# The up matrices of a mixture of experts on a second DMA queue

### Which function is being tuned?

```python
def reference(...):
    mod = silu(c) @ w_ada + b_ada                      # six vectors of 2048
    a = rms_norm(h, g_mix_pre) * (1 + sc1) + sh1
    mix = token_mixer(a, ..., w_in, ..., w_out)        # attention and spatial gating
    h = h + gt1 * rms_norm(mix, g_mix_post)
    f = rms_norm(h, g_ffn_pre) * (1 + sc2) + sh2
    y = hier_moe(f, ..., w_gate, w_up, w_down)
    return h + gt2 * rms_norm(y, g_ffn_post)

def hier_moe(f, ...):                                  # 256 tokens, 4 groups of 4 experts
    # one group for each token, then the best 2 experts of it: comb[t, g, e]
    for g in range(4):
        h_gate = einsum('td,edf->etf', t, w_gate[g])   # D = 2048, F = 1024
        h_up = einsum('td,edf->etf', t, w_up[g])
        hid = silu(h_gate) * h_up * comb[:, g].T[:, :, None]
        y = y + einsum('etf,efd->td', hid, w_down[g])
    return y
```

### What does the change do?

Of each expert's 12 pieces, the four up pieces (q = 1, 3, 5, 7; slots 1, 3, 5 and again 1) are issued by GpSimd. SyncE issues the eight others, still in their order. Up pieces raise semaphores of their own, `up_in`, one for each of the slots 1, 3 and 5, and TensorE waits for those. The waits for free slots are the same, each now on the engine that issues the piece. GpSimd has to pass its other work first: it issues the up pieces of expert 0 in slots 1, 3 and 5 ahead of clearing T, the fourth behind it, and those of the other experts in a loop.

```diff
--- before.py
+++ after.py
@@ -166,6 +166,7 @@
             "x_in", "small_in", "vec_in", "c_in", "gain_in", "x2_in"))
         landed = [sem(f"landed{s}") for s in range(SLOTS)]
         slot_free = [sem(f"slot_free{s}") for s in range(SLOTS)]
+        up_in = [sem(f"up_in{s}") for s in (1, 3, 5)]
         chunk_in = [sem(f"chunk_in{s}") for s in range(2)]
         bias_in, gainrow_in = sem("bias_in"), sem("gainrow_in")
         constants = sem("constants")
@@ -238,6 +239,30 @@
 
         block = ctx.enter_context(nc.Block())
 
+        def load_slot(eng, i, e, q):
+            s = q % SLOTS
+            eng.wait_ge(slot_free[s], i * 2 + (FREED[s] + q // SLOTS))
+            if q == 5:
+                eng.wait_ge(w_done, TT * (WIN + WOUT))
+            if q < 8:
+                w = gate_d if q % 2 == 0 else up_d
+                src, dst = w[:, bass.ds(e, 1), 4 * (q // 2):4 * (q // 2) + 4, :], ada_slot(s)
+            else:
+                src, dst = down_d[:, bass.ds(e, 1), 2 * (q - 8):2 * (q - 8) + 2, :], down_slot(s)
+            eng.dma_start(dst.unsqueeze(1), src).then_inc(up_in[s // 2] if q in UP else landed[s], 16)
+
+        UP = (1, 3, 5, 7)
+
+        def wait_landed(pe, i, q):
+
+            s = q % SLOTS
+            if q in UP:
+                per = 2 if s == 1 else 1
+                pe.wait_ge(up_in[s // 2], i * (16 * per) + 16 * (q // SLOTS + 1))
+            else:
+                per = 1 if s in (3, 5) else 2
+                pe.wait_ge(landed[s], i * (16 * per) + 16 * (USED[s] + (1 if per == 1 else q // SLOTS + 1)))
+
 
         @block.sync
         def _(sp):
@@ -264,16 +289,8 @@
 
             def load_expert(i, e):
                 for q in range(12):
-                    s = q % SLOTS
-                    sp.wait_ge(slot_free[s], i * 2 + (FREED[s] + q // SLOTS))
-                    if q == 5:
-                        sp.wait_ge(w_done, TT * (WIN + WOUT))
-                    if q < 8:
-                        w = gate_d if q % 2 == 0 else up_d
-                        src, dst = w[:, bass.ds(e, 1), 4 * (q // 2):4 * (q // 2) + 4, :], ada_slot(s)
-                    else:
-                        src, dst = down_d[:, bass.ds(e, 1), 2 * (q - 8):2 * (q - 8) + 2, :], down_slot(s)
-                    sp.dma_start(dst.unsqueeze(1), src).then_inc(landed[s], 16)
+                    if q not in UP:
+                        load_slot(sp, i, e, q)
 
             sp.wait_ge(chunk_in[1], 16 * (WIN + WOUT))
             with sp.Fori(0, E) as i:
@@ -350,10 +367,23 @@
                            allow_small_or_imprecise_dtypes=True)
             nc.gpsimd.iota(items_f[0:1, 96:103], pattern=[[1, 7]], base=1, channel_multiplier=0,
                            allow_small_or_imprecise_dtypes=True).then_inc(constants, 1)
+            def load_up(i, e):
+                for q in UP:
+                    load_slot(pool, i, e, q)
+
+            for q in UP[:3]:
+                load_slot(pool, 0, 0, q)
             pool.wait_ge(logits_done, 1)
             nc.gpsimd.memset(T[:], 0.0).then_inc(y_clear, 1)
+            load_slot(pool, 0, 0, UP[3])
+            with pool.Fori(1, E) as i:
+                load_up(i, i)
             pool.wait_ge(list_ready, 1)
             n_extra = pool.value_load(items[0:1, 0:1], min_val=0, max_val=MAX_EXTRA)
+            with pool.If(n_extra > 0):
+                with pool.Fori(0, n_extra) as j:
+                    e = pool.value_load(items[0:1, bass.ds(j + 1, 1)], min_val=0, max_val=E - 1)
+                    load_up(j + E, e)
             pool.wait_ge(summed, n_extra * 8 + (8 * E + 5))
             nc.gpsimd.tensor_tensor(y_gained[:, 0, :], Y[:, 0, :], Gt[:, 1, :], ALU.mult).then_inc(gained, 1)
 
@@ -1303,7 +1333,7 @@
                             gather(g, u, width)
                     if m == 0 and q % 2 == 0:
                         pe.wait_ge(xT_ready, g * 8 + (2 * n + 2))
-                    pe.wait_ge(landed[s], i * 32 + 16 * (USED[s] + q // SLOTS + 1))
+                    wait_landed(pe, i, q)
                     for j in range(4):
                         k = 4 * n + j
                         for h in range(2):
```

### What did one profiled run look like?

One profiled execution on the slowest core, in us unless ns is written; L12 is line 12 of the kernel. 1 busy time (PEld: TensorE's weight loads), 2 busy tenths in 40 slices (PEclk: granted clock), 3 DMA queues, 4 the chain that ended last, 5 costly groups with the idle time before them and its releaser, 6 DMA issues.

```text
span 1529.6 us, 12809 instructions
## 1 busy us (share of the span) xinstructions
PE 1344.7 (88%) x5150; PEld 514.0 (34%) x5150; DVE 402.5 (26%) x724; ACT 153.2 (10%) x263; POOL 35.3 (2%) x70
## 2 busy tenths in 40 slices
PE   0649999998999799998899998889999989999885
PEld 0104445544444542222243222243322224322221
DVE  0217465667761601111102101101111010211113
ACT  1001002221110310000020000011000002000001
POOL 1000000000001000000000000000000000000001
PEclk9878999999899799999999999999999999999996
DMA  8997999885786689999999999999999999999992
GB/s 294 386 403 281 348 375 367 326 319 223 272 313 231 264 326 368 416 413 412 416 410 415 415 410 416 413 411 416 365 416 414 411 415 412 413 416 409 415 414 116
DMA packets 130465, 561.12 MB, mean 367 GB/s; under 512 B 9612, under 2 KB 10708, under 8 KB 113512
## 3 DMA queue, kind: packets, MB, share of 16 engines
q1 hardware_dynamic: 111816, 508.66, 82.8%
q0 software_dynamic: 11888, 48.24, 8.4%
q10 hardware_dynamic: 6704, 3.38, 0.8%
HBM read 558.12 MB, written 2.10 MB: 366 GB/s over the span
## 4 chain that ended last, share of the span: by engine, by line
PE 63%; DMA 23%; SPq 6%; DVE 3%; ACTq 2%; issue 2%; ACT 1%; DVEq 0%
PE ps L1310 20%; PE ps L1110 18%; DMA ring<-in_w_up 9%; PE ps L1338 9%; DMA ring<-in_w_down 7%; PE ps L1281 6%; SPq L276 5%; DMA ring<-in_w_ada 4%; PE ps L1267 4%; DMA ring<-in_w_in 2%; PE ps L1079 2%; PE ps L1098 1%; PE ps L1092 1%; ACTq L373 1%; ACTq L374 1%
## 5 line engine op out<-in xcount | busy, mean ns | idle before, releaser
L1310 PE MATMUL ps<-ring,X 128*64 128x512 f32 x2048 | 463.8, 597 | 27.2 <-DMA ring<-in_w_gate 13.4
L1110 PE MATMUL ps<-ring,T 128*128 128x512 f32 x704 | 303.9, 593 | 2.4 <-DVE Z L742 1.3
L1338 PE MATMUL ps<-ring,bias_rows 128*64 128x512 f32 x1024 | 237.6, 620 | 18.9 <-DVE bias_rows L1009 10.7
L1310 PEld LDWEIGHTS ps<-ring,X 128*64 128x64 f32 x2048 | 137.8, 136 | 335.9 <-issue 273.0
L988 DVE TENSOR_TENSOR T<-T,ps 128x512 f32<-128x512 f32 x128 | 87.7, 687 | 618.7 <-PE ps L1281 618.7
L1110 PEld LDWEIGHTS ps<-ring,T 128*128 128x128 f32 x704 | 133.4, 190 | 170.2 <-issue 165.5
L1281 PE MATMUL ps<-gain_rows,Z 64*128 64x512 f32 x256 | 145.4, 673 | 5.7 <-DVE T L988 4.4
L1338 PEld LDWEIGHTS ps<-ring,bias_rows 128*64 128x64 f32 x1024 | 73.5, 142 | 172.8 <-issue 139.2
L678 DVE SCALAR_TENSOR_TENSOR ring<-ring,vec_cols 128x1024 f32<-128x1024 f32 x77 | 98.9, 1285 | 2.8
L1079 PE MATMUL ps<-ring,c_wide 128*32 128x512 f32 x320 | 49.7, 765 | 35.5 <-DMA ring<-in_w_ada 29.1
L1281 PEld LDWEIGHTS ps<-gain_rows,Z 64*128 64x128 f32 x256 | 40.7, 195 | 105.3 <-issue 88.0
(11 more groups left out here) (215 smaller groups left out, 486.4 us busy)
## 6 DMA issues: line engine op xcount, KB each, us to landing
ring<-in_w_gate SPq DMA_DIRECT2D x64, 2048.0 KB, 22.2
ring<-in_w_up SPq DMA_DIRECT2D x64, 2048.0 KB, 23.4
ring<-in_w_down SPq DMA_DIRECT2D x64, 2048.0 KB, 23.3
ring<-in_w_ada SPq DMA_DIRECT2D x48, 2048.0 KB, 16.7
ring<-in_w_in POOLq DMA_DIRECT2D x14, 2048.0 KB, 15.4
ring<-in_w_out POOLq DMA_DIRECT2D x8, 2048.0 KB, 8.6
X<-in_x ACTq DMA_DIRECT2D x1, 2048.0 KB, 12.5
Z<-in_x POOLq DMA_DIRECT2D x1, 2048.0 KB, 13.4
```

What stands on the lines that cost most here:

```text
L1110: ins = M.matmul(ps[:, W0B + t, :], T[:, kk, P * t:P * t + P], chunk_slot(4 + half)[:, k, :], start=(kk == 0), stop=(kk == KC - 1))
L1310: ins = M.matmul(ps[64 * h:64 * h + 64, q % 2, :], xT[:, k, BLK * m:BLK * m + BLK], ada_slot(s)[:, j, CH * h:CH * h + CH], start=(k == 0), ...
L1338: ins = M.matmul(ps[64 * h:64 * h + 64, 5 + cc, :], w, down_slot(s)[:, j, 1024 * h + CH * cc:1024 * h + CH * cc + CH], start=(k == 0), sto ...
```

### How long did it take before?

| | us |
|---|---|
| median of 3 executions | 1530.45 |
| the three executions | 1526.79, 1537.78, 1530.45 |
| span of the profiled execution | 1529.6 |
| TensorE busy | 1344.7 (88%) |
| VectorE busy | 402.5 (26%) |
| ScalarE busy | 153.2 (10%) |
| GpSimd busy | 35.3 (2%) |
| 561.12 MB moved | mean 367 GB/s |

### What was predicted before the run?

The prediction took the kernel to be bound by its transfers where the change acts. It added 6 us for dearer bytes to 1530 us, giving 1536 us, 8 times in 10 between 1522 and 1562.

### Faster or slower?

The kernel now needs 1.7% more time.

| | before | after |
|---|---|---|
| median, us | 1532.01 (4 executions) | 1558.51 (4 executions) |
| lowest to highest, us | 1526.79 to 1537.78 | 1548.77 to 1562.04 |
| span of the profiled execution, us | 1529.6 | 1556.6 |
| its own time, us | not recorded | 1558.18 |
| TensorE busy, us | 1344.7 | 1367.7 |

The ratio of the times, after over before, is 1.0172, with a 95% interval of 1.0127 to 1.0217: 1.7% slower, 26.5 us between the medians (some 20 to 33 us by the interval).

What follows compares the result with a forecast made beforehand.

Steps and rivals of the forecast that it cites:

- within 1%: Whole kernel: the time after the change stays within 1% of the time before; chance 0.59.
- the transfers bound the expert stage: Expert stage: the DMA engines are full at 404 to 413 GB/s; TensorE is busy 181 to 186 of each 200 us.
- a fuller queue could win at most 14 us: Expert stage: 390 MB need 944 us at 413 GB/s, of 958 us that pass; at most about 14 us to win.
- issuing from GpSimd is off the path: GpSimd's queue: issuing costs 0.88 us per piece on an idle engine, so it adds nothing to the path.
- 6 us for a dearer byte on two queues: Expert stage: with both queues at work, bytes cost 1% more during two thirds of 944 us, giving +6 us.
- strongest way to a clearly slower end: Whole expert stage: two queues hold 402 GB/s, so 390 MB take 970 us instead of 944, giving 1556 us.
- TensorE's reserve of 7% and the full slots absorb most of the landing out of order: Expert stage: pieces landing out of TensorE's reading order make it wait, but some 7% reserve and full slots absorb most.

### Why was the prediction right in its range and wrong in its cause?

The prediction was 1536 us, between 1522 and 1562, with "within 1%" as the likeliest case. The median of 1558.51 us lies in the range, but the kernel got 1.7% slower, which had been given 0.32. The main cause is none of the terms that the prediction added up: at the start of three of the four groups of experts TensorE came so late that the DMA engines ran out of free slots, and the 9.5 MB that they didn't move there are 23 us at 413 GB/s.

**That the transfers bound the expert stage, and that a fuller queue could win at most 14 us: right.** The DMA engines were idle for only 9.7 us of the stage before, and nothing was won.

**That issuing from GpSimd is off the path, as the engine is idle: right in the main.** An issue takes it 0.74 us. With all twelve pieces of each expert on its queue the kernel took 1536.7 us against 1531.3, and the order of landing was the old one.

**The term of the sum, 6 us for a dearer byte on two queues: wrong.** From 850 to 1000 us both kernels moved 414 GB/s. The 397 to 408 GB/s that the prediction read ahead of the experts had another cause (the shorter rows of those pieces are a guess that no run tried). Its strongest way to a clearly slower end, 402 GB/s through the whole stage and so 1556 us, came out near the time by luck: that rate was not there. The upper part of the range rested on it, so that the measured time lies in the range is luck too.

**That TensorE's reserve of 7% and the full slots absorb most of the landing out of order: this step failed, and it is the main cause.** TensorE was busy for some 93% of the expert stage. But this mean says little, as the gather adds 15.7 us (a fourth of the 62.7 us that its matmuls are busy) to the first expert of each group. By an estimate such an expert has some 72 us of work (93% of 61 us, and the gather), while its twelve pieces take 61 us at 413 GB/s. TensorE falls behind there, and the DMA engines live on the pieces that are still to land.

With one queue, TensorE follows the landings with waits of about 0.4 us, and a piece is under way for 22 to 23 us. On two queues GpSimd's, with a third of the bytes, is served out of turn: an up piece lands 17.1 us after its issue, a gate piece 24.2 us. TensorE stands for up to 7.5 us (2.3 before) at an expert's first gate piece and then finds the following pieces landed, so fewer are still to land. Its clock is at the lower of its two levels, 1.2 GHz instead of 2.4 GHz, more often: at 1220 us, behind a wait of 6.60 us, 16 matmuls took 5.86 us instead of 3.65, and over the stage the clock takes 49.5 us instead of 18.7 (1 less the granted clock, summed).

At the start of a group it comes late, all six slots are full, and the DMA engines stop. Before the change they moved 414, 368 and 413 GB/s around the starts of the second, third and fourth group, after it 373, 304 and 331. In the rest of the stage both kernels moved the same. These three starts are the 23 us by which the transfers end later; the end of the kernel lies another 4 us further from it, at 36 us instead of 32, as TensorE is late there too.

By the Trainium skill (DMA: Bandwidth & Descriptors, Queues, rings and completion order), each DMA engine takes turns between the queues that have work for it, a packet from each. The landing times of 17.1 and 24.2 us agree with it.

The Trainium skill (DMA: Bandwidth & Descriptors, SWDGE vs HWDGE vs iDMA) calls SyncE's path, whose descriptors come from hardware, faster to set up than GpSimd's, where software writes them. The run with everything on GpSimd's queue took 5 us more, so this can't be the 26 us; whether it is the 5 us, no run shows.

These runs stand behind the cause:

- With the order back, by one queue instead of two (GpSimd's alone), the loss is 5.4 us, and the DMA engines are idle for 10.4 us of the expert stage, against 9.7 us before the change and 28.0 us after it.
- With a quarter of the gate and up products left out, which makes TensorE some 100 us less busy, two queues take 1524.9 us and one takes 1519.3 us. The long waits and the low clock are still in that trace; of the loss of 26.5 us, 5.6 are left.
- With half of the gather left out, which takes work from the first expert of each group alone, two queues take 1534.0 us and one takes 1521.7 us, and the idle time on two queues is down to 10.7 us. Of the 26.5 us, 14.2 go with this work, and 10.5 of the 12.3 us that are left still lie at the three group starts.

What stays open is how the loss splits between the smaller stock of transfers under way and the slower clock. Both matter at a group's start. The clock: of these three starts, it fell in the kernel before at the third group's alone, and only there did the engines run dry. The stock: with half of the gather left out, both kernels had a mean clock of 0.90 from 1050 to 1100 us, and one queue moved 411 GB/s there, two queues 390; and two queues with an even split moved 355 GB/s at the third group's start at full clock.

The mean clock of a whole execution explains the smaller part. Over the 34 executions of the kernel before whose clock is recorded (0.945 to 0.962, 1526.3 to 1537.8 us), a clock lower by 0.01 went with some 4.6 us more, by a fitted line. The four executions after the change have clocks of 0.938 to 0.948. By this estimate that is about 5 of the 26.5 us. At 0.948 the changed kernel took 1548.8 us, the kernel before 1530.4 to 1535.5. TensorE's busy time doesn't settle it: it grew by 23.0 us with the change, but with a quarter of the products left out it grew by 24.4 us from one queue to two, and the time by 5.6 us only.

By the Trainium skill (TensorE: Matmul & The Clock Gate, HAM oscillation), waits for transfers bring the array's clock to half and the work behind them starts slowly; the 5.86 us behind the wait of 6.60 us agree. No run held the clock up with the up pieces alone on the second queue.

Open as well is why an even split between the two queues still took 1546.5 us, 15.1 us more than the kernel before. There pieces landed 21.5 to 22.8 us after their issue whatever their kind, and the mean clocks were those of the kernel before (0.946 to 0.958). TensorE's longest wait was 3.8 us, but the one trace is of the fastest execution, at 1537.3 us. So the uneven share of the queues is at most a part of the cause.

### What carries over to other kernels?

Where one consumer reads a ring of buffers in a fixed order and the DMA engines are already full, expect that a second queue moves nothing faster and changes the order: here the queue with fewer bytes ran ahead, and the pieces needed first came late. Look at the waits one by one, not at their sum: TensorE's weight loads waited for pieces 78 us in all before the change and 54 us after it, but 2.3 us at most before and 7.5 us after. And take the reserve at the heaviest step of the loop, not as a mean of the stage: the mean of 7% hid the group starts, at which there was none.

### What did the runs show of the hardware?

- GpSimd's software-fed queue kept the DMA engines at 412 to 414 GB/s in full stretches with all 192 expert pieces on it, at 0.74 us of GpSimd's time per 2 MB; I had expected a visibly dearer byte.
- Two queues at once moved the same 413 GB/s as one, but a 2 MB piece on the queue with a third of the bytes landed in 17.1 us where the other queue's gate pieces took 24.2 us and its down pieces 18.5 us (medians). With every second piece on each queue all kinds took 21.5 to 22.8 us.
- A wait of 1.46 us of TensorE for VectorE, the same in both kernels at the start of the second, third and fourth group, was followed in some groups by 10 to 17 us at half the clock and in others by none: none, 10 and none before the change, 10, 17 and 17 after it. In the timeline before and after, the four matmuls behind this wait took:

```profile
1308.81 1.98 PE L1281 MATMUL ps<-gain_rows,Z 64*128 64x512 f32 x4 [1.46 <-DVE T L988]
```

```profile
1327.49 3.77 PE L1311 MATMUL ps<-gain_rows,Z 64*128 64x512 f32 x4 [1.46 <-DVE T L1018]
```

The work around this wait is the same in both. What decides between the two outcomes was not found.
